# Ten weight tiles in the expert stage up to expert 11, one selection buffer, and four experts combined on chip

### Which function is being tuned?

```python
def hier_moe(h, w_rg, b_rg, w_re, b_re, w_gate, w_up, w_down):     # T = 512 tokens, D = 1024, FF = 512
    ...
    # top-1 of 4 groups, top-2 of 8 experts in the group: gate (T, 2), expert_id (T, 2), 32 experts in all
    ...
    def expert_block(args):
        rows, e = args
        xb = x_pad[rows]
        return (jax.nn.silu(xb @ w_gate[e]) * (xb @ w_up[e])) @ w_down[e]
    ...
    ys = ys.reshape(n_rows, D) * buf_w[:, None].astype(ys.dtype)
    out = jax.ops.segment_sum(ys, buf_tok, num_segments=T + 1)[:T]

def reference(...):
    for l in range(2):
        h = rms_norm(x, norm1_g[l])
        proj = h @ w_in[l]                       # 1024 x 2304
        ...                                      # three mixers: HGRN2, grouped-query attention, S5
        x = x + (mixed @ w_out[l])
        h = rms_norm(x, norm2_g[l])
        x = x + hier_moe(h, ...)
    return rms_norm(x, final_norm_g)
```

### What was edited?

A tenth tile lies in `raw` 3584 to 7168 (seven eighths of it) and `hbuf` 5632 to 6144. It holds the gates of experts 3, 7 and 11; up to expert 11 four gate slots are used in turn, then three as before. The gate of expert 3 is asked for when the router's transposes are done. To free `raw`, there is one selection buffer in place of two, so a selection is built after the last product with the one before it, and the small tiles move. Experts 28 to 31 are combined on chip: 28 and 29 ahead of down 30, expert 30 behind its down product, and only then gate and up of expert 31. The down tile of expert 30 goes ahead of gate and up of expert 31 in the queue. The gathers wait for the stores of experts up to 27 and for gate and up of expert 29. The gathered rows are added ahead of the hidden rows of expert 31, and four additions are left behind the last product.

```diff
-LATE = NE - 2
+FOUR_GATES = 12
...
-        pick = [raw[:, 1024 * i:1024 * i + NB * GC].rearrange("p (b s) -> p b s", b=NB) for i in range(2)]
-        slot_ids = raw[:, 6656:6656 + GC]
+        pick = raw[:, 0:NB * GC].rearrange("p (b s) -> p b s", b=NB)
+        slot_ids = raw[:, 768:768 + GRP * CAP]
...
-        second = raw[:, 2048:2048 + NB * GC].rearrange("p (b s) -> p b s", b=NB)
+        second = hbuf[:, 6144:6144 + NB * GC].rearrange("p (b s) -> p b s", b=NB)
...
+        e_e, e_s = (raw[CAP * i:CAP * i + CAP, 1024:1536] for i in range(2))
+        hid = [raw[CAP * i:CAP * i + CAP, 1536:2048] for i in range(2)]
+        hidT = [raw[:, 2048 + 256 * i:2304 + 256 * i].rearrange("p (k c) -> p k c", k=FT) for i in range(2)]
+        y_sb = [tile(raw, 2560 + 512 * i) for i in range(2)]
+
+        gathered = [raw[:, at:at + 1024] for at in (0, 4608, 5632, 7168, 8192)] + [
+                    qd[:, 0:1024], qd[:, 1024:2048], hbuf[:, 4096:5120]]
+        weighted, weighted_t = (raw[:, 4608 + 512 * i:5120 + 512 * i].rearrange("p (b s) -> p b s", b=NB) for i in range(2))
+        selT = [tile(raw, 3584), tile(raw, 4096), tile(hbuf, 7680), tile(hbuf, 5632)]
         rel_late = small[:, 8:16]
...
-        GATHERED, COMPLETE = (1, 3, 6, 9), (5, 8, 11, 12)
-        WEIGHED, COUNTED = (22, 24), 27
+        ADDED = 5 * NB
+        COMPLETE = range(ADDED - NB + 1, ADDED + 1)
+        WEIGHED, COUNTED = (22, 24, 26, 28), 27
+        FIRST_OVER = len(WEIGHED) + 3 * NB
+        EARLY_BANK = (0, 6, 0, 6)
...
-        W_gate = [slot_tile[3 * i].rearrange("p (k c) -> p k c", k=KT) for i in range(3)]
+        TENTH = (raw[:, 3584:7168], hbuf[:, 5632:6144])
+        W_gate = {3 * i: [tile(slot_tile[3 * i], FF * k, FF) for k in range(KT)] for i in range(3)}
+        W_gate[9] = [tile(TENTH[0], FF * k, FF) for k in range(KT - 1)] + [TENTH[1]]
...
+        def gate_slot(e):
+
+            return (0, 3, 6, 9)[e % 4] if e < FOUR_GATES else 3 * (e % 3)
+
+        def gate_loaded(e, layer):
+
+            mine = [i for i in range(NE) if gate_slot(i) == gate_slot(e)]
+            before = 0 if gate_slot(e) == 3 else len(mine) * layer
+            return (32 if gate_slot(e) == 9 else 16) * (before + mine.index(e) + 1)
...
+            def gate_weights(e):
+                to = gate_slot(e)
+                if to == 9:
+                    sp.dma_start(TENTH[0], wg[base + e, :, 0:FF * (KT - 1)]).then_inc(slot[9], 16)
+                    sp.dma_start(TENTH[1], wg[base + e, :, FF * (KT - 1):FF * KT]).then_inc(slot[9], 16)
+                else:
+                    sp.dma_start(slot_tile[to], wg[base + e]).then_inc(slot[to], 16)
...
+            sp.wait_ge(s["rms2"], on("rms2") + 1)
+            sp.wait_ge(s["rlT"], on("rlT") + NB)
+            gate_weights(3)
             sp.wait_ge(s["dest"], on("dest") + 2)
             sp.dma_start(slot_tile[6], wg[base + 2]).then_inc(slot[6], 16)
...
+                    down_weights(e - 1)
                 sp.wait_ge(s["gu"], e - 2)
-                sp.dma_start(slot_tile[at], wg[base + e]).then_inc(slot[at], 16)
+                if e + 1 < FOUR_GATES + 3:
+                    gate_weights(e + 1)
+                elif e >= FOUR_GATES + 3:
+                    gate_weights(e)
                 sp.dma_start(slot_tile[at + 1], wu[base + e]).then_inc(slot[at + 1], 16)
-                if e >= 4:
+                if 4 <= e < NE - 1:
                     down_weights(e - 1)
             down_weights(NE - 1)
 
...
             def gate_up(e):
                 at = WIN * (e % GRP // 2) + (WIN - CAP) * (e % 2)
                 i = 3 * (e % 3)
-                pe.wait_ge(slot[i], loaded(i, e, layer))
+                pe.wait_ge(slot[gate_slot(e)], gate_loaded(e, layer))
                 pe.wait_ge(s["xp_e"], e + 1 if e < 2 else GRP * (e // GRP) + GRP)
                 if e >= 2:
                     pe.wait_ge(s["hid"], e - 1)
                 pe.wait_ge(slot[i + 1], loaded(i + 1, e, layer))
-                gate_up_of(e % 2, xT[e // GRP % 2][:, :, at:at + CAP], W_gate[e % 3], W_up[e % 3], halves=(e == 0))
+                gate_up_of(e % 2, xT[e // GRP % 2][:, :, at:at + CAP], W_gate[gate_slot(e)], W_up[e % 3], halves=(e == 0))
...
                     pe.wait_ge(s["ye"], e - 1)
+                if e == NE - 1:
+                    pe.wait_ge(s["moe"], on("moe") + 2 * NB)
                 pe.wait_ge(slot[i], loaded(i, e, layer))
...
             gate_up(0)
             for e in range(NE):
-                if e + 1 < NE:
+                if e + 1 < NE - 1:
                     gate_up(e + 1)
                 hidden(e)
+                if e == NE - 2:
+                    pe.wait_ge(s["cv"], 2 * len(WEIGHED))
+                    pe.wait_ge(s["ye"], e)
+                    for b in range(NB):
+                        if b >= 2:
+                            pe.wait_ge(s["moe"], on("moe") + b - 1)
+                        combined(b, list(zip(selT[0:2], y_sb)), EARLY_BANK[b])
                 if 1 <= e < GRP - 1:
                     pick_part(GRP + 2 * e - 2)
...
+                    pe.wait_ge(s["ye"], e + 1)
+                    for b in range(NB):
+                        pe.wait_ge(s["moe"], on("moe") + NB + b - 1)
+                        combined(b, [(selT[2], y_sb[0])], EARLY_BANK[b])
+                    gate_up(NE - 1)
                 if e in WEIGHED:
...
-                combined(b, list(zip(selT, y_sb)))
+                combined(b, [(selT[3], y_sb[1])], 2 * b)
             with pe.If(n_over > 0):
                 with pe.Fori(0, n_over) as i:
-                    gates_loaded = pe.snap((i + (NE + 1) // 3 + 1) * 16)
...
                 act.wait_ge(s["dn"], e + 1)
-                if e >= 2:
+                if 2 <= e < LATE + 2:
                     act.wait_ge(y_out[par], 16 * (e // 2) + STORED * layer)
+                elif e >= LATE + 2:
+                    act.wait_ge(s["cb"], len(WEIGHED) + NB)
                 A(y_sb[par], pb[5 + par][:, :], ACT.Copy, scale=0.5).then_inc(s["ye"], 1)
...
+                if e == NE - 2:
+                    gate_exp(NE - 1)
...
+            def first_selection():
+                of = small[:, 0:2 * NB]
+                for half in range(2):
+                    w = slice(WIN * half, WIN * half + WIN)
...
-                        TT(pick[group % 2][:, b, w], pick[group % 2][:, b, w], second[:, b, w], ALU.add).then_inc(s["oh"], 1)
-
-            selection(0)
+                        TT(pick[:, b, w], pick[:, b, w], second[:, b, w], ALU.add).then_inc(s["oh"], 1)
+
+            def selection(group):
+                link(TS(rel_at, small[:, 0:2 * NB], -float(GC * group), None, ALU.add))
+                dve.wait_ge(s["xp"], GRP * group)
+                ids = slot_ids[:, 0:GC]
+                for b in range(NB):
+                    ins = TS(pick[:, b, :], ids, rel_at[:, b:b + 1], None, ALU.is_equal)
+                link(ins)
+                for b in range(NB):
+                    ins = STT(out=pick[:, b, :], in0=ids, scalar=rel_at[:, NB + b:NB + b + 1], in1=pick[:, b, :],
+                              op0=ALU.is_equal, op1=ALU.add)
+                link(ins)
+                for b in range(NB):
+                    TS(pick[:, b, :], pick[:, b, :], rstd[:, b:b + 1], None, ALU.mult).then_inc(s["oh"], 1)
+
+            first_selection()
             TS(bump, place, FAR, 2.0 * FAR, ALU.is_ge, ALU.mult)
             link(TT(rows_all, rel_all, shift, ALU.add))
             TS(rel_late, rows_all, -float(CAP * LATE), None, ALU.add)
...
-            selection(1)
...
             def gathered_rows(b):
                 dve.wait_ge(s_rows[b], 32 * layer + 32)
                 for j in range(2):
-                    if j:
-                        dve.wait_ge(s["moe"], on("moe") + GATHERED[b])
+                    dve.wait_ge(s["moe"], on("moe") + (2 * NB + 2 * b + 1 if j else NB + b + 1))
                     i = NB * j + b
                     STT(out=x[:, b, :], in0=gathered[2 * b + j], scalar=gate_w[:, i:i + 1], in1=x[:, b, :],
                         op0=ALU.mult, op1=ALU.add).then_inc(s["moe"], 1)
...
-                          banks[:, 2 * b:2 * b + 2, :], ALU.add)
-
-            def combined(b):
-                dve.wait_ge(s["cb"], b + 3)
-                add_block(b).then_inc(s["moe"], 1)
+                          banks[:, first_bank:first_bank + 2, :], ALU.add)
+
+            def combined(b, batch):
+                dve.wait_ge(s["cb"], len(WEIGHED) + NB * batch + b + 1)
+                if batch:
+                    dve.wait_ge(s["moe"], on("moe") + (b + 1 if batch == 1 else 2 * NB + 2 * b + 2))
+                add_block(b, 2 * b if batch == 2 else EARLY_BANK[b]).then_inc(s["moe"], 1)
...
             hidden_rows(0)
             for e in range(NE):
                 hidden_t(e)
+                if e == NE - 2:
+                    dve.wait_ge(s["kept"], on("kept") + NB)
+                    for batch in range(2):
+                        for b in range(NB):
```

(63 more changed lines are left out.)

29 lines of the change are left out of this document (12 added, 17 removed).

### Where does the old version spend its time?

One profiled execution on the slowest core, in us unless ns is written; L12 is line 12 of the kernel. 1 busy time (PEld: TensorE's weight loads), 2 busy tenths in 40 slices (PEclk: granted clock), 3 DMA queues, 4 the chain that ended last, 5 costly groups with the idle time before them and its releaser, 6 DMA issues.

```text
span 1664.3 us, 20438 instructions
## 1 busy us (share of the span) xinstructions
PE 1556.2 (94%) x8292; PEld 821.3 (49%) x8292; DVE 629.5 (38%) x1226; ACT 430.9 (26%) x778; POOL 374.5 (23%) x440
## 2 busy tenths in 40 slices
PE   8999999979999999998799999998999999999975
PEld 4655666546444444443356546655554444444422
DVE  1686635471221222211417856364512211222115
ACT  3554740211111111111235647303111111111112
POOL 5472860000000000000364539400000000000003
PEclk9999999989999999999999999999899999999998
DMA  9200303659999999999930012065699999999996
GB/s 395 118 1 13 140 1 86 272 208 401 412 427 427 428 426 426 427 427 427 362 151 1 1 41 113 1 196 234 250 371 421 426 427 426 427 428 426 429 428 245
DMA packets 54082, 468.77 MB, mean 282 GB/s; under 512 B 18985, under 2 KB 19113, under 8 KB 27458
## 3 DMA queue, kind: packets, MB, share of 16 engines
q1 hardware_dynamic: 46738, 451.12, 65.6%
q0 software_dynamic: 7104, 16.24, 2.7%
q10 hardware_dynamic: 144, 0.07, 0.0%
HBM read 446.44 MB, written 26.74 MB: 284 GB/s over the span
## 4 chain that ended last, share of the span: by engine, by line
PE 73%; DMA 18%; DVE 5%; ACT 2%; issue 1%; POOL 0%; SPq 0%; POOLq 0%; DVEq 0%
PE bank L884 20%; DMA ring<-wu 18%; PE bank L551 11%; PE bank L914 9%; PE bank L687 7%; PE bank L876 6%; PE bank L860 2%; PE bank L626 2%; PE bank L545 2%; PE bank L613 2%; PE bank L641 2%; PE bank L522 1%; PE bank L901 1%; PE bank L741 1%; PE bank L539 1%
## 5 line engine op out<-in xcount | busy, mean ns | idle before, releaser
L884 PE MATMUL bank<-ring,hbuf 128*64 128x512 f32 x704 | 312.8, 598 | 21.8 <-DMA ring<-wu 21.8
L885 PE MATMUL bank<-ring,hbuf 128*64 128x512 f32 x704 | 313.2, 599 | 0.0
L2046 POOL DMA_INDIRECT expert_rows<-raw_qd,store_rows x60 | 58.8, 980 | 1066.1 <-ACT raw_qd L1276 894.9
L1799 DVE COPY raw_qd<-bank 128x256 f32<-128x256 f32 x64 | 27.2, 425 | 699.4 <-PE bank L901 696.7
L551 PE MATMUL bank<-hbuf,ring 128*128 128x512 f32 x480 | 210.0, 594 | 0.0
L884 PEld LDWEIGHTS bank<-ring,hbuf 128*64 128x64 f32 x704 | 95.8, 138 | 220.9 <-issue 220.8
L914 PE MATMUL bank<-ring,raw_qd 128*64 128x512 f32 x352 | 160.5, 598 | 5.2 <-DVE raw_qd L1799 4.1
L884 PE MATMUL bank<-raw_qd,hbuf 128*64 128x512 f32 x320 | 145.9, 610 | 16.2 <-DMA hbuf<-wu 13.9
L916 PE MATMUL bank<-ring,raw_qd 128*64 128x512 f32 x352 | 160.5, 598 | 0.0
L876 PE MATMUL bank<-raw_qd,x 128*128 128x192 f32 x896 | 159.5, 332 | 0.0
L1269 ACT ACTIVATE raw_qd<-bank 64x512 f32<-64x512 f32 x64 | 37.8, 590 | 445.7 <-PE bank L885 445.7
(11 more groups left out here) (374 smaller groups left out, 2251.0 us busy)
## 6 DMA issues: line engine op xcount, KB each, us to landing
ring<-wg SPq DMA_DIRECT2D x44, 2048.0 KB, 22.9
ring<-wu SPq DMA_DIRECT2D x44, 2048.0 KB, 27.7
ring<-wd SPq DMA_DIRECT2D x44, 2048.0 KB, 26.6
ninth_slot<-wd SPq DMA_DIRECT2D x20, 2048.0 KB, 27.6
hbuf<-wu SPq DMA_DIRECT2D x20, 2048.0 KB, 27.6
raw_qd<-wg SPq DMA_DIRECT2D x20, 2048.0 KB, 22.9
ring<-w_in SPq DMA_DIRECT2D x8, 2048.0 KB, 14.2
ring<-w_out SPq DMA_DIRECT2D x4, 2048.0 KB, 8.5
```

The source lines that it names most:

```text
L884: mm(pb[2 + par][0:CAP, :], tokens[:, k, :], gates[:, k, :], start=(k == 0), stop=(k == KT - 1))
L885: last = mm(pb[2 + par][CAP:P, :], tokens[:, k, :], ups[:, k, :], start=(k == 0), stop=(k == KT - 1))
L2046: G.indirect_dma_start(out=half_rows, out_offset=bass.IndirectOffsetOnAxis(ap=store_i[:, e:e + 1], axis=0), in_=y_sb[e % 2], in_offset=Non ...
```

### What were the times without the change?

| | before |
|---|---|
| time, median of 3 runs (lowest to highest) | 1663.07 us (1662.14 to 1663.87) |
| the profiled execution's own time | 1666.44 us |
| span of its records | 1664.3 us |
| mean granted TensorE clock | 0.982 |

### What was predicted before the run?

Weight transfers were taken to set the pace late in an expert stage. Per layer 10.3 us saved against 9 to 10 lost, with transposes giving back 1 to 2, was summed to 0 to -4 us: 1661 us, range 1652 to 1669.

### Faster or slower?

Slower: a run takes 0.73% more time than it did.

| | before | after |
|---|---|---|
| time, median (lowest to highest), 5 runs each | 1663.07 us (1662.14 to 1666.76) | 1675.35 us (1672.60 to 1678.70) |
| ratio to before, 95% interval | | 1.0073 (1.0054 to 1.0091) |
| the profiled execution's own time | 1666.44 us | 1674.95 us |
| span of its records | 1664.3 us | 1672.8 us |
| mean granted TensorE clock | 0.982 | 0.981 |

The change makes the kernel slower by 12.3 us in the medians. The two profiled executions differ by 8.5 us, so the traces explain that much; the rest is spread between executions, of which the changed kernel has more. These are lines of the page after that answer to those shown of before.

The account below looks back on a forecast made before the run.

Parts of the forecast that it names:

- The tenth tile and the spared stores: Early gate in the idle queue frees 4.9 us of the full stretch; two row stores less give about 1.2 us.
- Start of the last gate and up: Expert 31: last up tile lands near 811 instead of 801.5 us; TensorE's own work comes to the same time.
- From there to the last addition: End of the expert stage: last up tile to last addition takes 20.5 instead of 30.8 us, saving 10.3.
- The slower side: Gathered rows land late; VectorE's eight additions hold the last down product 4 us a layer, 1670 us; slower: 0.25.
- The next layer's transposes: After the first layer's last additions: no longer hidden between additions, they give back 1 to 2 us.
- The sum: Over two layers, savings against losses give 0 to -4 us, hence 1661 us.

### Why was the prediction wrong?

**The main cause.** The changed kernel is slower because of the new end of the expert stage: four experts combined on chip in three combinations instead of two experts in one, two of these combinations and down 30 ahead of the last gate and up, and the gathered rows added ahead of the last hidden rows. The tenth tile is a gain. With the tenth tile and the old end the kernel takes 1654.98 us (before: 1662.90); with the new end and nine tiles 1685.66 us. So the new end costs 20.4 us of the changed kernel's 1675.35 us.

The traces show where. Before, TensorE waits 3.35 us for the last up tile, between the down products of expert 29 and gate and up of expert 31. Now 18.3 us stand in that place, of which 3.2 us are waits for ScalarE and VectorE and the rest is TensorE's own products; from the start of expert 30 to that of expert 31 it takes 30.4 us instead of 15.0. The down product of expert 30 in it is only moved, but the combinations of a layer have grown from 7.14 to 15.35 us. Then the last hidden rows stand behind eight gathered additions. Moving four of those additions behind the last hidden rows takes off 8.4 us, and combining expert 30 together with 31 at the end, as one combination less ahead of the last gate and up, another 6.1 us. With the kept copies early besides, 1659.49 us, about 4.5 us are left to the old end. That rest was not tested by itself. In the trace of that kernel TensorE still has the combination of experts 28 and 29, 7.14 us, ahead of the last gate and up, and comes to it at 806.03 without a pause, for 796.60 us with the old end. The weights would not allow much more: the last up tile lands at 805.3 for 796.5 us.

**The tenth tile and the spared stores, forecast at 4.9 and 1.2 us a layer: right.** Gate and up of expert 30 start 5.7 us earlier in the first layer (780.84 for 786.50). In the second they start 1.9 us earlier although the layer's first weight products begin 4.6 us later, so 6.5 us there. Taking the tile out costs 10.3 us.

**Start of the last gate and up, forecast near 811 us: right, but by one of its two reasons only.** It came at 811.22. The prediction gave two reasons that happened to meet: the last up tile landing up to 9 us later, and TensorE's own work ahead of it. The tile landed at 803.8 us, not 811. Against the old end with ten tiles (796.5 us) that is 7.3 us later; with 4.9 for the down tile now ahead of it, 2.4 are left for the gathers less the spared stores, where the prediction had about 10 less 1.2. That term was mis-sized, and it was luck that the other reason gave the same time. The work ahead of it was the limit: with the kept copies early it started at 809.9, with one combination less (and four additions late) at 806.1. From the end of the kept copies (797.28) that work took 13.9 us, against about 13 in the prediction; half of the first combination had already run beside the copies.

**From there to the last addition, forecast at 20.5 us: this step failed.** It took 26.4 us. The prediction's sum counted gate and up, hidden rows, down, rows, combination and additions end to end, as if VectorE were free. But in VectorE's program the eight gathered additions (8.83 + 1.28 us) stand ahead of the last hidden rows and could start only at 812.47, once the second early combination had been added. They held the hidden rows from 818.95 to 822.65, 3.7 us. After a pause of 5.81 us TensorE's granted clock was 0.52 from 825 to 830 us, nearly all of it the lower of its two levels (1.2 GHz), and five of the eight pairs of down products took 1.06 to 1.12 us, about 0.43 us more a pair, 2 us in all. By the prediction's own terms, hidden rows and their turning took 7.0 us instead of 3, and the down products 5.9 instead of 3.6. The hold and the clock make nearly all of the 5.9 us, and two layers of it are 12 of the 14 us by which the measured 1675.35 us lies above the 1661 us forecast. With four additions moved behind the hidden rows the stretch took 21.7 us.

**The slower side was named, with the wrong reason.** The prediction's way to 1670 us was just these additions ahead of the last hidden rows, 4 us a layer, but only if gathered rows landed late, and it gave a slower kernel 0.25. They need not be late: VectorE went from 812.47 to 822.62 without a wait for any of them. What made them collide was their place behind the second combination's additions. And the fall of the clock, 2 us a layer, was left out of the price.

**The next layer's transposes, which used to hide between the additions, forecast to cost 1 to 2 us of the gain: they did not.** From the end of the last addition to the end of these transposes it is 7.8 us before and 7.0 us after.

**The sum.** As written, the forecast's terms do not give its 0 to -4 us: 10.3 us saved against 9 to 10 lost is 0.3 to 1.3 us a layer, and with the transposes as a cost of 1 to 2 us once the change is between -1.6 and +1.4 us, some 1663 us instead of 1661. That is small beside the miss. The end after the last up tile became shorter by 4.4 us (30.8 to 26.4) instead of 10.3, against a start that is 9.7 us later: 5.3 us lost in the first layer and 8.5 us in both. The remaining 3.8 us between the traces' 8.5 and the medians' 12.3 are spread between executions, and what makes that spread was not looked into.

### What carries over to other kernels?

A wait for memory on the critical path is only as much free room as the engine really idles in it. The last up tile took 37.4 us from issue to landing, but TensorE idled for 3.35 us of them; 18.3 us of its products and of waits for other engines were put there. Before moving work ahead of the last tile, compare it with that idle time, and go through each engine's program in order for what now stands ahead of the last short operation on the path: here 10.1 us of additions ahead of 1.4 us of hidden rows. Test the parts of a change apart: here the tenth tile was worth 8 to 10 us and the new end cost 20.

### What did the runs show of the hardware?

- The gathers took little from the weights and were slow themselves. Eight gathers of 0.5 MB, issued in 9 us into a full weight queue, landed 11.2 to 25.8 us after their issue; before, behind nearly all the weights, the last two took 6.2 us. The last up tile was delayed by only about 2.4 us, net of two stores less. The Trainium skill, "DMA: Bandwidth & Descriptors", section "Queues, rings and completion order", states that a DMA engine takes turns between its queues packet by packet. The traces agree: the gathers neither wait for the weight tiles queued before them (the first gather, issued at 781.7, landed at 792.9; the last up and down tiles, issued at 763.2 and 780.4, landed at 803.8 and 810.0) nor hold them up as a block.
- TensorE's clock after a pause isn't settled by the length of the pause alone. After 5.81 us the products ran at the lower level in both layers; after 2.13 us they did in the first layer of the kernel with four gathered additions behind the last hidden rows (1.12 us) and not in its second (0.64 us). Each product takes 0.59 us at the higher level and 1.06 us at the lower; five of eight pairs at the lower cost 2 us at the end of the stage.
